# A mixture-of-experts step with one fixed block per expert, token lists by one-hot products, results scattered to token rows and plain reads in the combination

## What was changed

Every expert has one fixed block, expert e being block e, and up to 16 extra blocks follow for experts with more than 128 tokens, in a loop without prefetch. The list of a fixed block is a product of two one-hot matrices: position in the expert by expert, weighted with the row number plus one. The result row of an assignment is twice its token plus its choice, so results are scattered by GpSimd to token rows, and the combination reads them in order. The table in DRAM stays for the extra blocks alone; it is filled during the first nine fixed blocks and read in the fourteenth. Weights have four buffers with fixed addresses, and the first two experts are loaded without waiting for the routing. The small loads of the routing stage and the later rows come before the output weight. The zero fill of `expert_out` is gone.

```diff
 # project_output, the order of loads (SP)
                 sp.dma_start(wr[:, :, GROUPS:NL], d["w_router"][0]...).then_inc(loaded, 16)
+                sp.dma_start(br[:, 0:GROUPS], d["b_group"][0].partition_broadcast(P)).then_inc(loaded, 16)
+                sp.dma_start(br[:, GROUPS:NL], d["b_router"][0].partition_broadcast(P)).then_inc(loaded, 16)
                 load_rows(2)
+                ...
+                load_rows(3)
                 for i in range(4):
                     sp.dma_start(w[:, 2 * i:2 * i + 2, :], d["w_out"][0]...).then_inc(w_loaded[i], 16)
-                load_rows(3)
-                sp.dma_start(br[:, 0:GROUPS], ...)
-                sp.dma_start(br[:, GROUPS:NL], ...)
-                ...
-                sp.wait_ge(experts_found, 1)
-                load_expert(k, sp, 0, 0)
-                sp.wait_ge(first_asked, 1)
-                load_down(k, sp, 0, 0)
-                load_expert(k, sp, 1, 1)
-                load_down(k, sp, 1, 1)
+                for e in range(2):
+                    load_gates(k, sp, e, e)
+                    load_down(k, sp, e, e)
 # project_output, TensorE: the list
+                def list_rows(b):
+                    a, e = BATCHES[b]
+                    pe.wait_ge(listed, b + 1)
+                    for o in range(a, e):
+                        n = height(o)
+                        for i in range(2):
+                            last = nc.tensor.matmul(acc[:, WQ:WQ + EXPERTS], here[0:n, o - a, i, :], mine_of[0:n, o, i, :],
+                                                    start=(o == 0 and i == 0), stop=(o == LAST and i == 1))
+                    last.then_inc(rows_listed, 1)
...
+                route(LAST)
+                list_rows(0)
                 rank(1)
-                route(LAST)
+                list_rows(1)
                 rank(2)
+                list_rows(2)
 # project_output, VectorE, in place(b)
+                    link(V.tensor_tensor(mine_of[:, a:e], A[:, a:e], row1[:, a:e]..., ALU.mult))
+                    if b:
+                        dve.wait_ge(rows_listed, b)
+                    for o in range(a, e):
+                        for i in range(2):
+                            last = link(V.tensor_scalar(here[:, o - a, i, :], iota[:], sparse[:, o, i:i + 1], None, ALU.is_equal))
+                    dve.sem_inc(listed, 1)
 # project_output, GpSimd: the scatters of the list and its read are gone
-                scatter(0)
...
+                for i in range(2):
+                    nc.gpsimd.indirect_dma_start(out=k.x[i][:], out_offset=None, in_=d["ffn_in"],
+                                                 in_offset=bass.IndirectOffsetOnAxis(ap=k.token_of[:, i:i + 1], axis=0),
+                                                 bounds_check=ROWS - 1, oob_is_err=False).then_inc(k.gathered[i], 16)
 # experts, SP
+                for e in range(2, EXPERTS):
+                    i = e % RING
+                    if e >= RING:
+                        sp.wait_ge(gu_done, e - RING + 1)
+                    load_gates(k, sp, e, i)
+                    if e >= RING:
+                        sp.wait_ge(y_done, e - RING + 1)
+                    load_down(k, sp, e, i)
...
-                    sp.dma_start(d["expert_out"][bass.ds(b * P, P), :], y[:, i].rearrange("p b n -> p (b n)")).then_inc(stored[i], 16)
 # experts, GpSimd
+                def store(b):
+                    pool.wait_ge(y_kept_a, b + 1)
+                    pool.wait_ge(y_kept_v, b + 1)
+                    nc.gpsimd.indirect_dma_start(out=d["expert_out"], out_offset=bass.IndirectOffsetOnAxis(ap=k.row_of[:, b:b + 1], axis=0),
+                                                 in_=y[:, b % 2].rearrange("p b n -> p (b n)"), in_offset=None,
+                                                 bounds_check=2 * ROWS + EXPERTS + EXTRA - 1, oob_is_err=False).then_inc(stored[b % 2], 16)
+                for b in range(EXPERTS):
+                    if 0 < b < EXPERTS - 1:
+                        pool.wait_ge(x_turned, b)
+                        nc.gpsimd.indirect_dma_start(out=x[(b + 1) % 2][:], out_offset=None, in_=d["ffn_in"],
+                                                     in_offset=bass.IndirectOffsetOnAxis(ap=k.token_of[:, b + 1:b + 2], axis=0),
+                                                     bounds_check=ROWS - 1, oob_is_err=False).then_inc(gathered[(b + 1) % 2], 16)
+                    store(b)
+                    if b < NT:
+                        n = HEAD_ROWS if b == NT - 1 else P
+                        for i in range(2):
+                            nc.gpsimd.indirect_dma_start(
+                                out=d["slot_row"], out_offset=bass.IndirectOffsetOnAxis(ap=k.slot_at[0:n, b, i:i + 1], axis=0),
+                                in_=k.rows_at[0:n, b, i:i + 1], in_offset=None).then_inc(scattered, 16)
 # combine, SP in place of GpSimd
+                    sp.dma_start(y[0:n, t % HELD], d["expert_out"][2 * r0:2 * (r0 + n)].rearrange("(p j) n -> p j n", j=2)).then_inc(fetched[t % HELD], 16)
-                        nc.gpsimd.indirect_dma_start(out=y[j][t % 3][0:n, :], out_offset=None, in_=d["expert_out"], ...)
```

More of the change, by code:

```diff
@@ L64 @@
 DE = 256
[L65 to L66 removed]
+EXTRA = 2 * ROWS // P
+RING = 4
 LAT_TILES = NT // 3
 CAP = (ROWS + P - 1) // P * P
[L69 removed]
+NO_ROW = 1 << 17
 BANK = 512
@@ L2298, in _, with load_gates, load_down @@
                     nc.scalar.activation(part[:, q:q + 1], m[:, q, 0:1], ACT.Exp, bias=ntop[:, q:q + 1], scale=MLA_SCALE).then_inc(fin_a, 1)
[L2301 to L2313, removed]
+def load_gates(k, sp, e, i):
+    for to, name in zip(k.w[i], ("w_gate", "w_up")):
+        sp.dma_start(to[:], k.dram[name][0, e].rearrange("(p c) n -> p (c n)", p=P)).then_inc(k.w_loaded[i], 16)
+def load_down(k, sp, e, i):
+    sp.dma_start(k.w[i][2][:], k.dram["w_down"][0, e].rearrange("(p c) n -> p (c n)", p=P)).then_inc(k.d_loaded[i], 16)
 def project_output(k):
@@ L2367, in project_output @@
                                        "hT_kept", "routed", "logits_kept"))
[L2368 to L2373, removed]
+        cleared, step, counted, ranked, placed, listed = (s.sem(f"ro_{n}") for n in (
+            "cleared", "step", "counted", "ranked", "placed", "listed"))
+        rows_kept, found, found_turned = (s.sem(f"ro_{n}") for n in ("rows_kept", "found", "found_turned"))
+        rows_listed = s.sem("ro_rows_listed")
+        exps_asked, weights_asked, acted = (s.sem(f"ro_{n}") for n in ("exps_asked", "weights_asked", "acted"))
         ROWS_AT = [(0, 1), (1, 2), (2, 4), (4, LAST)]
@@ L2416, in store @@
                     pool.dma_start(d["ffn_in"][r0:r0 + n, :], h[0:n, o % HB, :]).then_inc(stored[o % HB], 16)
[L2418 to L2428, removed]
@@ L2435, in _ @@
-                for o in range(6):
+                    nc.gpsimd.memset(k.x[i][:], 0.0).then_inc(cleared, 1)
+                for o in range(NT):
                     store(o)
-                scatter(0)
[L2438 to L2445, removed]
@@ L2707, in experts @@
     KE = DE // P
-    wg_d = d["w_gate"][0].rearrange("e (p c) f -> e p (c f)", p=P)
-    wu_d = d["w_up"][0].rearrange("e (p c) f -> e p (c f)", p=P)
-    wd_d = d["w_down"][0].rearrange("e (p c) n -> e p (c n)", p=P)
+    LIST_AT = 14
     with k.scope() as s:
-        wg, wu, wd, idx, x = k.wg, k.wu, k.wd, k.idx, k.x
+        k.w += [[s.sb(f"ex_{n}{i}", [P, KD * DE]) for n in ("wg", "wu", "wd")] for i in range(2, RING)]
+        x = k.x
         w_loaded, d_loaded, gathered = k.w_loaded, k.d_loaded, k.gathered
@@ L2722, in experts @@
         yps = s.ps("ex_yps", [P, 2, BANK])
-        idx_ready = s.sem("ex_idx_ready")
+        sps = s.ps("ex_sps", [P, BANK])
         stored = [s.sem(f"ex_stored{i}") for i in range(2)]
-        gather_due, load_due = (s.sem(f"ex_{n}") for n in ("gather_due", "load_due"))
+        scattered, slots_loaded, slots_kept, slots_turned, extra_listed, listing = (s.sem(f"ex_{n}") for n in (
+            "scattered", "slots_loaded", "slots_kept", "slots_turned", "extra_listed", "listing"))
+        columns_ready, gather_due, store_due, load_due = (s.sem(f"ex_{n}") for n in ("columns_ready", "gather_due", "store_due", "load_due"))
         x_turned, x_kept_a, x_kept_v, gu_done, silu_done, h_done, y_done, y_kept_a, y_kept_v = (
@@ L2728, in experts, with extras @@
                                        "y_done", "y_kept_a", "y_kept_v"))
-        TURNS = (BLOCKS - 5) // 2
-        def turns(eng, body):
-            more = eng.value_load(k.turns[0:1, 0:1], min_val=(2 * ROWS // P - 4) // 2, max_val=TURNS)
-            body(0, 0, 2)
-            body(1, 1, 2)
-            with eng.Fori(0, TURNS) as i:
-                with eng.If(i < more):
-                    body(i * 2 + 2, 0, 2)
-                    body(i * 2 + 3, 1, 2)
-            body(more * 2 + 2, 0, 2)
-            body(more * 2 + 3, 1, 1)
-            body(more * 2 + 4, 0, 0)
-            return more
-        def fixed(b):
```

(192 more changed lines are left out.)

186 lines of the change are left out of this document (92 added, 94 removed).

## The computation

```python
def hier_route(h, w_group, b_group, w_router, b_router):
    lg = (h @ w_group).astype(jnp.float32) + b_group.astype(jnp.float32)
    grp = jnp.argmax(lg, axis=-1).astype(jnp.int32)
    gate_g = jnp.take_along_axis(jax.nn.softmax(lg, axis=-1), grp[:, None], axis=-1)
    le = ((h @ w_router).astype(jnp.float32) + b_router.astype(jnp.float32)).reshape(
        -1, N_GROUPS, EXPERTS_PER_GROUP)
    le = jnp.take_along_axis(le, grp[:, None, None], axis=1)[:, 0]
    top_v, top_i = lax.top_k(le, TOP_K)
    return grp[:, None] * EXPERTS_PER_GROUP + top_i, gate_g * jax.nn.softmax(top_v, axis=-1)

def moe_experts(h, expert_id, weight, w_gate, w_up, w_down):
    ...  # each assignment gets a slot; an expert's slots are padded to blocks of 128
    def expert_block(args):
        tok, e = args
        xb = h[tok]
        return (jax.nn.silu(xb @ w_gate[e]) * (xb @ w_up[e])) @ w_down[e]
    y = lax.map(expert_block, (slot_tok.reshape(n_blocks, MOE_BLOCK), blk_expert))
    y = y.reshape(n_slots, -1) * slot_w[:, None]
    return jnp.zeros_like(h).at[slot_tok].add(y)
```

## The kernel as it stood

| | |
|---|---|
| median of 3 runs | 2549.96 us (2546.58 to 2551.71) |
| the profiled execution | 2545.29 us, span 2543.6 us |
| granted TensorE clock, mean | 0.94 |
| PE, DVE, ACT, POOL busy | 89%, 47%, 32%, 25% of the span |
| routing (from the first load to the first expert product) | 1959 to 2078 us |
| expert blocks | 2078 to 2489 us, 33 blocks |
| combination | 2494 us to the end |

### One profiled run, no edit

How to read it: one execution, slowest core, us unless ns; L and a number is a source line. 1 busy time by engine, 2 the same in 40 slices (tenths; PEclk the granted TensorE clock), 3 DMA queues, 4 the chain that set the end, 5 groups by cost and what they waited for, 6 DMA issues and landing times. The chain is left out here.

```text
span 2543.6 us, 48721 instructions
## 1 busy us (share of the span) xinstructions
PE 2268.4 (89%) x20094; PEld 1801.6 (71%) x20094; DVE 1204.6 (47%) x2143; ACT 802.0 (32%) x1747; POOL 642.8 (25%) x690
## 2 busy tenths in 40 slices
PE   6999999999889999879999999789896649999991
PEld 5999999999878888734665656544443638888870
DVE  6266654333057777533555555567674421111115
ACT  5157761123023333313555455422222201111112
POOL 0320000110044555304333333144341120100003
PEclk9999999999969999989999999989998569999995
DMA  5482223343264343140000000199994449999976
GB/s 149 150 260 79 87 80 108 109 151 117 85 166 133 112 142 102 52 146 1 26 26 27 26 26 26 55 358 339 349 341 154 162 166 323 320 325 323 320 263 218
DMA packets 204636, 407.05 MB, mean 160 GB/s; under 512 B 37489, under 2 KB 143381, under 8 KB 183550
## 3 DMA queue, kind: packets, MB, share of 16 engines
q1 hardware_dynamic: 168941, 253.60, 30.6%
q0 software_dynamic: 35504, 150.71, 16.2%
HBM read 319.12 MB, written 94.04 MB: 162 GB/s over the span
## 5 line engine op out<-in xcount | busy, mean ns | idle before, releaser
L137 PE MATMUL pi_acc<-hT_hi,pi_w_hi 128*128 128x352 f32 (+1 forms) x1152 | 378.3, 328 | 0.0
L137 PE MATMUL pi_acc<-hT_lo,pi_w_hi 128*128 128x352 f32 (+1 forms) x1152 | 371.3, 322 | 0.0
L137 PE MATMUL pi_acc<-hT_hi,pi_w_lo 128*128 128x352 f32 (+1 forms) x1152 | 371.3, 322 | 0.0
L137 PEld LDWEIGHTS pi_acc<-hT_hi,pi_w_hi 128*128 128x128 f32 x1152 | 217.2, 189 | 4.0 <-issue 3.8
L137 PEld LDWEIGHTS pi_acc<-hT_lo,pi_w_hi 128*128 128x128 f32 x1152 | 217.0, 188 | 4.0 <-issue 3.8
L137 PEld LDWEIGHTS pi_acc<-hT_hi,pi_w_lo 128*128 128x128 f32 x1152 | 216.9, 188 | 0.0
L2200 DVE STREAM_TRANSPOSE as_latT<-as_lat 128x2048 f32<-128x2048 f32 x64 | 145.1, 2288 | 70.3 <-DMA as_rop<-cache_k_rope,rows_of 68.0
L1658 PE MATMUL at_sc<-at_keyT,at_qT 96*128 96x512 f32 (+5 forms) x480 | 161.1, 443 | 3.2 <-POOL at_qT L1588 2.3
L1914 ACT ACTIVATE at_p<-at_sc,at_nm 16x16 f32<-16x16 f32 (+5 forms) x144 | 100.8, 700 | 155.1 <-DVE at_nm L1777 154.0
L2818 PEld LDWEIGHTS ex_gu<-ex_xT,wg 128*128 128x128 f32 x1056 | 133.0, 201 | 19.6 <-issue 19.6
L1775 DVE TENSOR_REDUCE at_mx<-at_sc 16x1 f32<-16x16 f32 (+5 forms) x144 | 101.4, 704 | 95.7 <-PE at_sc L1662 94.7
(11 more groups left out here) (518 smaller groups left out, 4405.9 us busy)
## 6 DMA issues: line engine op xcount, KB each, us to landing
wg<-w_gate SPq DMA_DIRECT2D x33, 1024.0 KB
wu<-w_up SPq DMA_DIRECT2D x33, 1024.0 KB
wd<-w_down SPq DMA_DIRECT2D x33, 1024.0 KB, 7.8
pi_piece<-w_in SPq DMA_DIRECT2D x64, 384.0 KB, 3.6
expert_out<-pi_zero POOLq DMA_DIRECT2D x33, 512.0 KB, 11.8
expert_out<-ex_y SPq DMA_DIRECT2D x33, 512.0 KB, 8.2
projT<-pi_xr POOLq DMA_DIRECT2D x24, 524.0 KB, 3.5
convT<-pi_yn POOLq DMA_DIRECT2D x24, 512.0 KB, 2.9
```

What stands on the lines that cost most here:

```text
L137: last = nc.tensor.matmul(out, lhs[a], rhs[b], start=(start and i == 0), stop=(stop and i == 2))
```

## Forecast, written ahead of the run

Bounds: load order and a serial chain in routing, TensorE in the expert stage, VectorE behind reads in the combination. 28 + 12 + 5 - 28 = 17 us, rounded to 18 us saved: 2532 us, range 2502 to 2556.

## On the chip

Change in run time: +0.76%.

The changed kernel takes 2570.25 us (median; 2562.80 to 2571.33) against 2549.93 us before. The ratio is 1.0076, 95% interval 1.0060 to 1.0092: slower by 20 us.

| stretch (us) | before | after | difference |
|---|---|---|---|
| span start to the first expert product | 2078.2 | 2058.0 | -20.2 |
| first expert product to the end of the last output copy | 411.6 | 439.7 | +28.1 |
| end of the last output copy to the first instruction of the combination | 4.4 | 16.8 | +12.4 |
| from there to the end | 49.4 | 46.5 | -2.9 |

A forecast was written before the change was run, and what follows sets the result against it.

The forecast's parts named there:

- 28 us from routing: Routing stage: an earlier bias gives about 15 us, the list by one-hot products another 13 us.
- 12 us from an empty block: Expert stage: the 33rd block is empty, so 32 fixed blocks without extra ones save 12 us.
- 5 us from the combination: Combination: plain reads give about 5 us in VectorE's first 9.37 us wait for gathered rows and later waits.
- the stall behind the gather: Expert stage: one GpSimd queue holds scatter, list scatters, then next gather; about 28 us lost in all.
- Nine blocks: First nine expert blocks: two list scatters of about 1.3 us each precede the gather; stall about 3 us each.
- The others: Expert blocks without list scatters: stall below 0.5 us each.
- The length of the chain: Expert stage: start, scatter, gather issue and landing take about 7 us, 9.5 to 10 with list scatters.
- The rival that the gather lands 2 us later than reckoned in every block: Expert stage: landing behind scattered stores in all 31 blocks costs 62 us more, giving 2594 us; chance of slower 0.17.
- The early bias: Routing: bias loaded before rows and output weight; of a 16.07 us wait about 15 us comes back.
- the forecast of 13: Routing: list made by one-hot products in about 6 us, with the gather behind it, saves 13 us.

## Afterwards

### Why the prediction was wrong

The forecast was 2532 us, 18 us faster; the kernel is 20 us slower, at 2570.25 against 2549.93 us. The main cause is the order of work on GpSimd. The gather of the next block's rows is issued behind the scatter of the previous block's results, lands too late, and TensorE waits for it in 28 of 31 blocks: 37.5 us of waiting, and 46.9 us lost with the products that ran slower behind the waits. With each gather alone asked for one block earlier the kernel takes 2521.19 us, 49 us less than as changed and 30 us less than before, and TensorE waits for gathered rows no more. So everything else in the change together is worth about 30 us, and the late gather turns that gain into a loss.

The forecast added 28 us from routing, 12 us from an empty block and 5 us from the combination, and took off 28 us for the stall behind the gather: 17 us, which it rounded to 18. Point by point:

- *The stall was taken as 28 us.* The mechanism was right, and this is the term that was mis-sized: 46.9 us, 19 us more. Nine blocks, with two list scatters of about 1 us each ahead of the gather, were put at 3 us each and cost 3.5 (31.1 us in all). The others were put below 0.5 us each and then all but left out of the sum. They cost 15.8 us: 4.1 us in one block whose rows landed late, and 0.6 us on average in each of the rest. From the end of the output copy to the transposes there were 6.6 us of room, and start, scatter, gather issue and landing needed 7.4 (2256.44 to 2263.86). A margin that is negative in nearly every block cannot be rounded to nothing.
- *The length of the chain was not the error.* The forecast put it at about 7 us, and at 9.5 to 10 with the list scatters; in a later and an early block of the trace it took 7.4 and 9.2 us. The rival that the gather lands 2 us later than reckoned in every block, for 62 us more, thus points the right way, but its size was not seen. From issue to landing the gathers took a median of 5.0 us while weights stream in. The Trainium skill, "DMA: Bandwidth & Descriptors", section "Anatomy of one DMA — SWDGE (gpsimd) path", gives 2.0 us plus the bytes over 436 GB/s; 65 rows of 4 KB would be about 2.6 us by that, an estimate. The trace does not agree under this load, and the measurement decides.
- *The clock was not in the sum.* Of the 46.9 us, 37.5 are waiting. The rest are products that run slower: after a wait of 2.47 us a down product took 5.30 us, after the next, of 2.48 us, it took 3.60, and the mean granted clock of the stretch was 0.93, between the levels of 2.4 and 1.2 GHz. With waits of 0.7 us it stayed at 1.00. That is why the nine blocks cost more than their waits.
- *The list scatters were given nearly all of the blame.* Without them, and with the gather still behind the results, the kernel took 2548.62 us, 21.6 us less than as changed. More than half of the loss stays, 26.5 of 46.9 us by the trace.
- *Deeper prefetch of weights is not the culprit.* With two weight buffers instead of four the time is 2570.45 us, unchanged.
- *Routing was to give 28 us and gave 20.2.* The early bias gave what was expected: the projection of the 24 head rows starts at 1995.13 instead of 2010.89. From the end of ranking to the first expert product the way shrank by about 12 us (30.2 to 18.4), also near the forecast of 13. What was left out is what the list adds ahead of the later ranks: 1.9 us of one-hots per batch and list products of 2.8 us at a granted clock of 0.50. Between the head's projection and the end of ranking 7.4 us were given back; that the list takes all of them was not tested.
- *The empty block was worth more than the 12 us in the forecast.* The 33rd block took 12.16 us, and the loop around it cost another 7.2 us: one period of 17.04 us where eight turns were skipped, and about 0.17 us more in every second block. Both are gone, 19.4 us.
- *The handover to the combination was put at nothing.* It grew from 4.4 to 16.8 us. Two things are new there: the last results leave by a scatter from GpSimd, and each engine walks through 16 skipped turns of the extra loop behind it. Without the loop the trace shows 11.7 us, so about 5 of the 12.4 us are the loop. Whether the scatter makes the rest was not tested. The time of the kernel without the loop, 2569.27 us, does not tell the 5 us from its spread.
- *The combination was to give 5 us and gave 2.9* once its reads started.

The sum with the measured terms is 20.2 + 19.4 + 2.9 - 46.9 - 12.4 = -16.8 us, and 0.6 us more are lost in the first block: the 17.4 us by which the profiled spans differ. The failing step was to price the queue on GpSimd by its first nine blocks only, and to take an order that leaves no slack for harmless in the others. With that term at its measured size the forecast's sum would have been 2 us lost instead of 17 us gained. The handover, which had no term, makes 12.4 us of what is left, and the errors of the other terms nearly cancel.

### What to carry to other kernels

Where one engine issues both the stores of finished work and the loads of the next, ask for the load a block earlier than it is needed, so that it does not wait behind the store of the block just finished; with the gather one block ahead a landing of 6.1 us cost nothing, and with no slack one of 5.0 us, behind the scatters, cost 47 us over 31 blocks. Compute the slack of the chain in each kind of block, and multiply even half a microsecond of negative slack by the number of blocks. When a loop with a run-time count moves to the end of a stage, count its skipped turns as serial time.

### What the runs showed of the hardware

- In the expert blocks an indirect DMA with 128 indices keeps GpSimd 0.97 to 1.04 us, whether it moves 4 bytes or 4 KB per row, with 0.30 us between two; after another engine's result it starts about 0.85 us late. That row in the profile ends long before the rows have landed: 1.03 us for the row, against a median of 5.0 us from issue to landing. The Trainium skill, "Perfetto Trace Analysis", section "DMA Instruction — SWDGE (GPSIMD)", says that the reported end is that of descriptor generation and not of the data movement; the trace agrees.
- Single gathers landed later than the rest without a list scatter ahead of them: 7.0 us in one block of the changed kernel and 8.3 us in one without list scatters, against medians of 5.0 and 5.2 us.
- Waits of about 2.5 us in blocks of 14 to 17 us went with a mean granted clock of TensorE of 0.93; with waits of 0.7 us in blocks of 12.9 us it stayed at 1.00.
- Skipped turns of a loop on all engines are not free: the block in which eight were skipped took 4.9 us longer in the kernel before (17.04 against 12.16 us), and leaving out sixteen at the end of the stage shortened the gap there by about 5 us.
- From the last data of the last scatter to the next stage about 8 us passed with nothing recorded even without the loop (2517.8 to 2525.78); with a plain store by SP at that place, in the kernel before, it was 2.0 us (2492.2 to 2494.19). What makes the difference was not tested.
